# Prompt attention: the sums of probabilities inverted by way of 32x32 block transposes

**Profile.** How to read it: one execution, slowest core, us unless ns; L and a number is a source line. 1 busy time by engine, 2 the same in 40 slices (tenths; PEclk the granted TensorE clock), 3 DMA queues, 4 the chain that set the end, 5 groups by cost and what they waited for, 6 DMA issues and landing times. The chain is left out here.

```text
span 2023.9 us, 36206 instructions
## 1 busy us (share of the span) xinstructions
PE 1929.1 (95%) x12672; PEld 1823.2 (90%) x12672; DVE 968.0 (48%) x1710; ACT 739.1 (37%) x1532; POOL 456.7 (23%) x433
## 2 busy tenths in 40 slices
PE   6999997999779999999998799999999999999998
PEld 5999996776569999999997599999999999999997
DVE  6115044788567777777776733323222222223132
ACT  5111224666456666666665332111111111111011
POOL 3242233332200001000000553222222212122221
PEclk8999998999879999999998699999999999999999
DMA  6122000000122222222231111021111112020202
GB/s 222 43 69 71 11 12 17 1 0 1 47 69 71 71 74 74 73 73 73 74 83 77 42 52 42 22 63 29 55 52 31 52 36 69 14 78 10 73 16 102
DMA packets 180603, 108.47 MB, mean 54 GB/s; under 512 B 52132, under 2 KB 177154, under 8 KB 180276
## 3 DMA queue, kind: packets, MB, share of 16 engines
q1 hardware_dynamic: 180358, 107.21, 18.7%
q10 hardware_dynamic: 174, 0.30, 0.1%
HBM read 97.47 MB, written 10.00 MB: 53 GB/s over the span
## 5 line engine op out<-in xcount | busy, mean ns | idle before, releaser
L1903 PE MATMUL banks<-comb_hi,pageT_hi 128*128 128x272 f32 x1024 | 233.9, 310 | 0.0
L1793 DVE TENSOR_REDUCE k_sums<-k_sq 128x8 f32<-128x512 f32 x256 | 174.3, 681 | 91.2 <-ACT k_sq L1611 91.2
L2260 DVE TENSOR_TENSOR xT<-xT,banks 128x1074 f32<-128x1074 f32 x64 | 81.5, 1274 | 276.7 <-PE banks L244 276.7
L1903 PE MATMUL banks<-comb_hi,pageT_lo 128*128 128x272 f32 x1024 | 212.3, 289 | 0.0
L1903 PE MATMUL banks<-comb_lo,pageT_hi 128*128 128x272 f32 x1024 | 211.9, 288 | 0.0
L1611 ACT ACTIVATE k_sq<-banks 128x512 f32<-128x512 f32 x256 | 152.0, 594 | 141.3 <-PE banks L1903 138.3
L2142 ACT ACTIVATE a_hi<-relu 128x1074 fp32r<-128x1074 f32 x32 | 35.4, 1106 | 395.9 <-DVE relu L2248 395.9
L233 POOL TENSOR_TENSOR w_down_lo<-w_down_raw,w_down_hi 128x512 fp32r<-128x512 f32 x64 | 94.9, 1482 | 346.7 <-ACT w_down_hi L229 346.7
L244 PE MATMUL banks<-hf_hi,w_out_up_hi 128*128 128x358 f32 x768 | 169.6, 329 | 0.0
L2248 DVE SCALAR_TENSOR_TENSOR relu<-banks,ffn_norm_inv 128x1074 f32<-128x1074 f32 x32 | 40.9, 1277 | 268.8 <-PE banks L244 263.3
L244 PE MATMUL banks<-a_hi,w_down_lo 128*128 128x358 f32 x768 | 169.1, 328 | 0.0
(11 more groups left out here) (382 smaller groups left out, 3828.5 us busy)
## 6 DMA issues: line engine op xcount, KB each, us to landing
page_latents<-in_cache_kv_latent SPq DMA_DIRECT2D x256, 128.0 KB, 2.1
w_out_up_raw<-in_w_up SPq DMA_DIRECT2D x32, 512.0 KB, 4.2
w_down_raw<-in_w_down SPq DMA_DIRECT2D x64, 256.0 KB, 2.7
w_in_raw<-in_w_in SPq DMA_DIRECT2D x17, 512.0 KB, 3.9
x_spill<-xT SPq DMA_DIRECT2D x1, 4296.0 KB, 14.0
xT<-x_spill SPq DMA_DIRECT2D x1, 4296.0 KB, 13.8
page_ropes<-in_cache_k_rope SPq DMA_DIRECT2D x256, 16.0 KB, 1.8
w_out_up_raw<-in_w_o SPq DMA_DIRECT2D x8, 512.0 KB, 4.2
```

The lines of the kernel that those rows point to most:

```text
L1793: nc.vector.tensor_reduce(ksum[par][:, j, :], sq[j % 2][:, :].rearrange("p (h c) -> p h c", h=H), AX_X, ALU.add)\
L1903: mm = pe.matmul(banks[:, 2 * (j % 2) + half, 0:WC], x[j % AHEAD][:, k, :], w[par][:, k, half, :], start=k == 0 and a == 0, stop=k == KL - ...
L2260: nc.vector.tensor_add(x, x, slot(s)[:, :, 0:TB]).then_inc(down.evacuated[s], 1)
```

**Old kernel.**

- time, median of 3: 2024.76 us (2024.29 to 2025.33)
- profiled execution, its own time: 2025.66 us
- its span in the profile: 2023.9 us
- TensorE busy, share of the span: 95%
- VectorE busy, share of the span: 48%
- ScalarE, GpSimd busy: 37%, 23%
- mean granted TensorE clock: 0.966 of full speed

**Computes.**

```python
s = jnp.einsum('bqhd,bkhd->bhqk', qblk, k).astype(jnp.float32) * ATTN_SCALE
s = jnp.where(kpos[None, :] <= qpos[:, None], s, -jnp.inf)
p = jax.nn.softmax(s, axis=-1).astype(v.dtype)
return jnp.einsum('bhqk,bkhd->bqhd', p, v)
```

**Patch.** For each chunk VectorE no longer takes the reciprocal of all columns, in two halves in two goes. In the first go it transposes the chunk's sums in blocks of 32x32 into a second tile. All partitions of a block hold the same sum of a query, so after the turn each of the 32 columns of a block holds the same 32 queries, one on each partition. In the second go it takes the reciprocal of one column in 32 (13, 12 or 8 columns instead of 400, 384 or 256), and transposes this back, the column read 32 times over, into `g.sums`. The second go waits twice on VectorE's own earlier results. The first chunk has 400 columns, so the tile is widened by 16 columns that are set to one at the start.

```diff
-    g.sums = low.take("probability_sums", [P, TP], F32)
+    SW = 32
+    g.sums = low.take("probability_sums", [P, TP + SW - TP % SW], F32)
+    turned_sums = ar.take("turned_sums", [P, (TP - 640) // SW + 1, SW], F32)
+    sum_inv = ar.take("sum_inverses", [P, (TP - 640) // SW + 1], F32)
...
-                pool.wait_ge(s["sums_inverted"], pair * (2 * NC) + (2 * c + 2))
+                pool.wait_ge(s["sums_inverted"], pair * NC + (c + 1))
...
+            nc.vector.memset(g.sums[:, TP:], 1.0).then_inc(s["ones_set"], 1)
+            v.wait_ge(s["ones_set"], 4)
...
-                c, half = go // 2, go % 2
+                c, back = go // 2, go % 2
                 q0, q1 = CHUNKS[c]
-                mid = (q0 + q1) // 2
-                if half == 0:
+                n = -(-(q1 - q0) // SW)
+                sums = g.sums[:, q0:q0 + n * SW]
+                turn = turned_sums[:, 0:n, :]
+                if not back:
                     v.wait_ge(s["out_copied"], (pair * 2 + 1) * NC + (c + 1))
-                cols = slice(mid, q1) if half else slice(q0, mid)
-                nc.vector.reciprocal(g.sums[:, cols], g.sums[:, cols]).then_inc(s["sums_inverted"], 1)
+                    nc.vector.transpose(turn.rearrange("p a b -> p (a b)"), sums).then_inc(s["sums_turned"], 1)
+                else:
+                    v.wait_ge(s["sums_turned"], pair * NC + (c + 1))
+                    nc.vector.reciprocal(sum_inv[:, 0:n], turn[:, :, 0:1].rearrange("p a o -> p (a o)")).then_inc(s["sums_found"], 1)
+                    v.wait_ge(s["sums_found"], pair * NC + (c + 1))
+                    nc.vector.transpose(sums.rearrange("p (a b) -> p a b", b=SW), sum_inv[:, 0:n].unsqueeze(2).broadcast_to([P, n, SW]))\
+                        .then_inc(s["sums_inverted"], 1)
```

More of the change, by code:

```diff
@@ L1016, in prompt_attention @@
         "ready gain_done ones_set q_head_ready k_head_ready v_head_ready unit_transposed unit_hi_done unit_lo_done scored copied "
-        "max_steps max_transposed max_found diag_done max_spread shifted exped pv_done out_copied sums_inverted normed").split()}
+        "max_steps max_transposed max_found diag_done max_spread shifted exped pv_done out_copied sums_turned sums_found sums_inverted normed").split()}
     UNITS = [[(True, 4, 4, 0)], [(True, 0, 4, 0)], [(False, 0, 4, 0)], [(False, 4, 4, 0)], [(True, 8, 1, 0), (False, 8, 1, 1)]]
@@ L1364, in loop @@
                     pe.wait_ge(s["ready"], 3)
-                    pe.wait_ge(s["ones_set"], 3)
+                    pe.wait_ge(s["ones_set"], 4)
                     for u in range(NU):
@@ L1638, in _ @@
             nc.vector.tensor_copy(fold[:, 1:QT, :], fold[:, 0:1, :].broadcast_to([P, QT - 1, HS])).then_inc(s["fold_steps"], 1)
-            nc.vector.reciprocal(g.sums[:, :], g.sums[:, :]).then_inc(s["prompt_sums_inverted"], 1)
+            nc.vector.reciprocal(g.sums[:, 0:TP], g.sums[:, 0:TP]).then_inc(s["prompt_sums_inverted"], 1)
             v.wait_ge(s["qab_done"], 1)
@@ L1693, in _ @@
             x = g.attnT[:, AW // P - 1, 0:TP]
-            nc.vector.tensor_mul(x, x, g.sums[:, :]).then_inc(s["prompt_normed"], 1)
+            nc.vector.tensor_mul(x, x, g.sums[:, 0:TP]).then_inc(s["prompt_normed"], 1)
             v.wait_ge(s["p0_done"], 1)
```

**Predicted.** TensorE and VectorE were taken to share the limit in prompt attention's heads, with about a third of the reciprocals' time on the path. Gains of 1.9 us from each of two heads and 2.0 from the last, 5.8, gave 2019.0 us, range 2016.2 to 2022.8.

**Outcome.** New time over old: 0.9959, so close to no change.

The changed kernel took 2015.95 us, median of 5 (2015.20 to 2018.17), against 2024.76 for the kernel before (2024.06 to 2026.98): ratio 0.9959, 95% interval 0.9948 to 0.9970. Run once more beside other runs of the kernel before, it took 2017.99 us, median of 7, against 2024.19: ratio 0.9969, interval 0.9958 to 0.9980. So the change gains between about 4 and 10.5 us, best guesses 8.3 and 6.3 (2024.76 x 0.0041, 2024.19 x 0.0031); the medians as they stand differ by 8.8 and 6.2.

A forecast was written before the change was run, and what follows sets the result against it.

The forecast's parts named there:

- What is removed and added: Per pair of heads, VectorE loses six reciprocals, 7.33 us, gains turns and short reciprocals, 3.9, and is freed of 3.4.
- The strongest way to lose: In VectorE's turns: 4-byte elements run at half pace, 6 us a pair, ending at about 2026 us; no separate chance given.
- The first two heads: First two loaded heads of prompt attention: 1.9 us gained from each, as the 3.9 us kept mostly fits into hidden time.
- The last inverting head: Last head with reciprocals in prompt attention: 2.0 us gained, stopping at TensorE's work.
- The upper bound of 7.5 us: Over the three loaded heads of prompt attention: a gain of at most about 7.5 us, with 5.8 expected.
- Nothing else changes: Outside the replaced reciprocals: no other change, the single long reciprocal after the stage included.
- one term too large by 1.0: The forecast's term for the last loaded head of prompt attention, 2.0 us gained.

The follow-up runs named there:

- one column a reciprocal: The kernel before, with each of the six reciprocals of a pair cut to one column, nearly all sums left uninverted; 2016.66 us, ratio 0.9962.

**Why the prediction was right in its direction and where its sum was off.**

The main cause of the gain is VectorE's time in the three heads that invert. The reciprocals of a pair took 7.33 us there and stood in VectorE's program order ahead of the shifts and maxima that TensorE waits for; turning, inverting one column in 32 and turning back takes 3.86. In head 2 TensorE's weight loads waited for those maxima for 2.1 us before the change and not at all after it. The three heads became 1.90, 1.92 and 0.96 us shorter, 4.78 in all, and 4.80 in a second pair of profiles. A kernel with no turns, whose reciprocals were merely cut to fewer columns, so that they took 3.91 us and left the other sums uninverted, had heads within 0.06 us of these. So it is the time that counts, not the instruction.

Point by point:

- *What is removed and added.* The prediction put six turns at 3.0 us and three short reciprocals with their waits at 0.9, 3.9 a pair. They measured 3.22 and 0.64, 3.86; that the sum fits so closely is in part luck, as the two misses cancel. VectorE waits on itself six times a pair and not three, at next to no cost. The turn ran at the pace of an elementwise pass, as assumed: by the turns of 256 and 416 columns it takes 1.04 to 1.09 ns a column more, the subtraction by 256 and 400 columns 0.99. The strongest way to lose, a turn at half that pace, did not occur. The Trainium skill, "Vector Engine (DVE) Microarchitecture Reference", section 3.8 The reshape front-end and per-opcode configuration, describes the 32x32 transpose as pipelined to sustain one element per cycle and lane; the trace agrees in that the turn's pace is that of the subtraction.
- *The first two heads.* Forecast 1.9 us each, measured 1.90 and 1.92. The argument, that much of the 7.33 us was hidden already and 3.9 would mostly fit, held: with one column a reciprocal these heads gained 2.43 and 2.42, so the change left 0.5 us in each.
- *The last inverting head.* Here the sum failed. The prediction expected 2.0 us, since VectorE was busy for 20.73 of 21.30 us and TensorE for 18.69 only, and took the rest for time that VectorE could give back. The head gave 0.96, and with hardly any inversion at all 1.48. TensorE's 2.6 us of idleness were mostly one stop at the end of the head, where it has no more scores to compute. The stop ends with a copy of an output by ScalarE, which stands behind an exponential in ScalarE's order; the scores of that exponential VectorE must first shift. The reciprocals make little of this stop. In the waits over this head (total, times, longest) the row of before,

```profile
PE banks L1358 <- ACT attnT L1156: 2.2, 1, 2.2
```

the rows of after,

```profile
ACT scoresT L1151 <- DVE scoresT L1260: 2.5, 2, 2.3
PE banks L1370 <- ACT attnT L1159: 2.5, 1, 2.5
```

and the row with one column a reciprocal,

```profile
PE banks L1359 <- ACT attnT L1156: 2.0, 1, 2.0
```

show that it did not shrink with the change and hardly with almost no inversion: the change took TensorE's small waits away and left the large one. The upper bound of 7.5 us was too high for the heads for the same reason; one column a reciprocal gave 6.3 in the three.

- *Nothing else changes.* This failed too. TensorE's granted clock fell to half of full speed for some 3 us behind that stop in both profiles of the kernel before and in neither of the changed one, and the end of head 7 took 12.47 us with the fall and 10.78 without: 1.69 us that the sum did not have. It is no effect of the load that the change took off head 6: with the change in the last of the three pairs alone the clock fell, with the change in the first two pairs alone it did not, and with one column a reciprocal it fell again. Nor does the length of the stop decide: a stop of 2.46 us was followed by the fall with the change in the last pair alone and not in the changed kernel; one of 2.23 us was in the kernel before, and one of 2.24 us was not with the change in the first two pairs alone. And the kernel alone does not fix where the clock falls. In work ahead of the stage the two profiles of the kernel before differ. Of each stretch the row has start and end, length, busy time of TensorE, its weight loads, VectorE, ScalarE and GpSimd, then the granted clock, third from the end. First profile:

```profile
208.00:213.00 5.00, 5.00 (x23) 5.00 (x22) 1.33 (x1) 0.85 (x1) 3.67 (x2) 0.66 0.47 55
250.00:256.00 6.00, 6.00 (x42) 6.00 (x42) 2.85 (x2) 3.41 (x3) 0.00 (x0) 1.00 0.00 0
```

and second profile:

```profile
208.00:213.00 5.00, 5.00 (x32) 5.00 (x33) 1.33 (x1) 1.32 (x2) 4.14 (x2) 1.00 0.40 48
250.00:256.00 6.00, 6.00 (x30) 6.00 (x30) 3.90 (x4) 2.85 (x2) 0.00 (x0) 0.72 0.00 0
```

The Trainium skill, "TensorE: Matmul & The Clock Gate", Part 1: The HAM clock gate, has the gate's watch run free and not start anew with a kernel. The runs agree in that two profiles of one kernel have the clock fall at different places. So the moment at which the stop comes may decide, and luck with it; this is argued from these cases and not shown by itself, and it stays open whether the change gains the 1.69 us in every execution.

- *The time.* Forecast 2019.0 us in 2016.2 to 2022.8. The median was 2015.95, 0.25 us under that range, and 2017.99 when measured again. Heads and clock together, 6.5 us, are the 5.8 of the forecast with one term too large by 1.0 and one missing of 1.7, so that the sum came near is in part luck. The 6.2 us between the second medians fit them. The 8.8 of the first exceed them by 2.3, which no difference in the heads accounts for; in the kernels made for the experiments, too, the median gain differs from what heads and clock give, by 0.3 us less to 1.6 us more, and the changed kernel's single executions range over 5 us (2015.2 to 2020.6). Where the rest of the first difference came from stays open.

**What to carry to other kernels.**

Where many partitions hold copies of one value, a slow operation on all copies can be done on one column in 32 between two block transposes: here the six reciprocals of a pair went from 7.33 to 3.86 us. What such a cut is worth is read from a neighbouring stage that lacks the work: a head without it took 22.6 us and one with it 25.0, so 2.4 us was all there was, and half of VectorE's time bought 1.9 of it. Before idle time of the other engine is counted as a gain, look at where it lies: one stop of 2.2 us at the end of a head isn't slack that a lighter VectorE fills.

**What the runs showed of the hardware that was not expected.**

TensorE's busy time is no floor. In head 2 the same matmuls, 126 in the trace, were busy for 22.88 us before, 21.82 after, and 21.81 with one column a reciprocal, all at a granted clock of 1.00. The single matmuls did not get shorter: the 35 that multiply by V took 413 ns in the mean each time. That the busy time takes in part of the pauses between pipelined matmuls would explain it; this is not shown.

A stop of TensorE of 2.0 to 2.5 us can be followed by a granted clock of half speed or pass without it, in one and the same stage of nearly identical kernels: stops of 1.96, 2.23 and 2.46 us were followed by it, others of 2.24, 2.41 and 2.46 us were not. The fall cost 1.69 us each time (12.47 against 10.78 us).
